# Gate and dt products from unsplit FP32 weights, all low parts on VectorE, and more places for prefetched weights

**Trace summary.** One profiled execution on the slowest core, in us unless ns is written; L12 is line 12 of the kernel. 1 busy time (PEld: TensorE's weight loads), 2 busy tenths in 40 slices (PEclk: granted clock), 3 DMA queues, 4 the chain that ended last, 5 costly groups with the idle time before them and its releaser, 6 DMA issues.

```text
span 613.1 us, 9660 instructions; the slowest of 8 cores (609.2 to 613.1 us)
## 1 busy us (share of the span) xinstructions
PE 524.2 (86%) x3745; PEld 416.5 (68%) x3745; DVE 410.7 (67%) x834; ACT 300.1 (49%) x568; POOL 102.8 (17%) x103
## 2 busy tenths in 40 slices
PE   6998999999999999999999999999999853333333
PEld 5988988788988888888888887886798541000000
DVE  3799899957869766766666668345495165945443
ACT  5669467667977545454544458354644112200001
POOL 2231120112000002200000000052211243243320
PEclk8999999999999999999999999999999995555555
DMA  7784562235422767777765661999848999999993
GB/s 226 248 264 160 173 219 104 86 122 171 138 104 88 241 218 238 219 247 243 237 229 181 177 202 37 291 306 330 279 168 257 311 344 336 326 336 339 340 335 111
DMA packets 33712, 137.68 MB, mean 225 GB/s; under 512 B 4004, under 2 KB 4532, under 8 KB 29572
## 3 DMA queue, kind: packets, MB, share of 16 engines
q1 hardware_dynamic: 28082, 101.71, 52.1%
q0 software_dynamic: 5376, 35.28, 17.0%
q10 hardware_dynamic: 210, 0.09, 0.1%
HBM read 136.92 MB, written 0.13 MB: 224 GB/s over the span
## 4 chain that ended last, share of the span: by engine, by line
PE 60%; DVE 15%; DMA 15%; ACT 3%; issue 2%; POOL 2%; DVEq 0%; POOLq 0%; ACTq 0%
PE AO L2072 27%; PE Y L2072 27%; DMA held<-in_experts,expert 8%; DVE CV L1312 7%; DVE wl L1176 4%; DMA held<-in_experts,last_rows 3%; PE M L2072 3%; DMA fin_g<-in_post 2%; DMA X<-in_x 1%; DMA raw<-in_stream 1%; POOL held L2055 1%; DVE equal_j L1786 1%; ACT wh L658 1%; PE M L2164 1%; PE M L2517 0%
## 5 line engine op out<-in xcount | busy, mean ns | idle before, releaser
L2072 PE MATMUL AO<-xhl,wh 128*128 128x256 f32 (+2 forms) x832 | 202.6, 323 | 2.1 <-ACT QK L744 0.8
L1176 DVE TENSOR_TENSOR wl<-raw,wh 128x1024 fp32r<-128x1024 f32 x112 | 142.2, 1274 | 56.2 <-ACT wh L658 55.5
L2072 PEld LDWEIGHTS AO<-xhl,wh 128*128 128x128 f32 x832 | 139.0, 191 | 16.2 <-issue 4.5
L658 ACT CAST wh<-raw 128x1024 fp32r<-128x1024 f32 x123 | 128.8, 1053 | 42.2 <-PE Y L2072 40.4
L2072 PE MATMUL AO<-xhl,wl 128*128 128x256 f32 (+1 forms) x544 | 149.4, 284 | 0.0
L2072 PEld LDWEIGHTS AO<-xhl,wl 128*128 128x128 f32 x544 | 103.2, 190 | 2.8
L2072 PE MATMUL Y<-held,spread 128*32 128x256 f32 x256 | 34.5, 634 | 60.1 <-DVE spread L1879 60.1
L2072 PEld LDWEIGHTS Y<-held,spread 128*32 128x32 f32 x256 | 6.5, 140 | 87.8 <-DVE spread L1879 87.8
L1870 DVE CUSTOM_DVE_ANT_0 dot_junk<-held,XR 128x1024 f32<-128x1024 f32 x32 | 39.2, 1226 | 34.9 <-DMA held<-in_experts,expert 33.6
L1312 DVE SCALAR_TENSOR_TENSOR CV<-UP,colp,CV 128x256 f32<-128x256 f32 x120 | 59.4, 548 | 1.2 <-ACT CV L763 0.9
L1953 POOL TENSOR_TENSOR wl<-raw,wh 128x1024 fp32r<-128x1024 f32 x11 | 27.9, 2540 | 150.1 <-ACT wh L658 150.1
(11 more groups left out here) (377 smaller groups left out, 820.1 us busy)
## 6 DMA issues: line engine op xcount, KB each, us to landing
raw<-in_stream SPq DMA_DIRECT2D x128, 512.0 KB, 4.5
early<-in_stream SPq DMA_DIRECT2D x34, 512.0 KB, 7.0
normed<-in_stream SPq DMA_DIRECT2D x11, 512.0 KB, 9.0
wide_raw<-in_stream SPq DMA_DIRECT2D x8, 512.0 KB, 17.5
rowg<-in_post SPq DMA_DIRECT2D x3, 512.0 KB, 5.1
X<-in_stream SPq DMA_DIRECT2D x3, 512.0 KB, 7.8
X<-in_x SPq DMA_DIRECT2D x2, 512.0 KB, 7.9
memx<-in_mem SPq DMA_DIRECT2D x1, 1024.0 KB
```

The source lines that it names most:

```text
L658: nc.scalar.copy(split_parts(b)[0], place).then_inc(split_hi, 1)
L1176: nc.vector.tensor_tensor(low, weights(b)[0], high.bitcast(F32), ALU.subtract).then_inc(split_lo, 1)
L2072: return nc.tensor.matmul(o, a, b, start=start, stop=stop)
```

**Old kernel.**

| What | Before |
|---|---|
| profiled execution, time / span of the slowest core | 615.1 / 613.1 us |
| spans of the eight cores | 609.2 to 613.1 us |
| PE, DVE, ACT, POOL busy | 524.2, 410.7, 300.1, 102.8 us |
| 30 to 60 us: PE / DVE busy, DMA share | 26.61 / 29.39 us, 0.67 |
| 90 to 120 us: PE / DVE busy, DMA share | 29.46 / 29.83 us, 0.26 |
| 400 to 415 us: PE / DVE busy, DMA share | 15.00 / 8.41 us, 1.01 |
| 430 to 460 us: PE / DVE busy, DMA share | 30.00 / 20.91 us, 0.67 |
| 460 to 520 us: PE / DVE busy, DMA share, clock | 43.05 / 29.17 us, 0.98, 0.86 |
| 520 to 613 us: PE / DVE busy, DMA share, clock | 31.86 / 49.75 us, 0.88, 0.50 |
| 455 to the end: bytes moved / by the software queue | 47.09 / 35.26 MB |
| `gain_row` and `fin_g`, issued from 482.30 us, to landing | 9.2 and 9.1 us |

**Reference program.**

```python
# first block: x (256 x 1024)
h = rms_norm(x, g); z = h @ w_in          # a, g, q, k, v and f_logit (8 columns)
u = silu(layer_norm(causal_depthwise_conv(a * sigmoid(g), conv_w, conv_b)))   # 31 taps
att = forgetting_attention(q, k, v, log_sigmoid(f_logit + b_forget))          # 8 heads of 64
x = x + rms_norm(concatenate([u, att]) @ w_out)
x = x + rms_norm(memory_cross_attention(rms_norm(x), rms_norm(mem)))
x = x + rms_norm(square(relu(rms_norm(x) @ w_up)) @ w_down)
# second block: 16 meta rows put ahead, 272 rows
proj = rms_norm(h) @ w_in                 # z, xbc, dt_raw (24 columns), sc_b, sc_c, sc_x
xbc = silu(causal_dwconv(xbc, w) + b); dt = softplus(dt_raw + dt_bias)
a = dt * A                                # decay_in = exp(segsum(a)), 24 heads
y = ssd_scan(xs, dt, A, B, C) + d_skip * xs; y = rmsnorm(y * silu(z))
h = h + concatenate([y, sc_b * causal_dwconv(sc_c * sc_x)]) @ w_out
s = (rms_norm(h) @ w_q) . sub_keys        # 8 heads, top 16 of 128 x 128 experts
h = h + sum_k gate_k * gelu(h . expert_u[k]) * expert_v[k]; out = rms_norm(h)
```

**Patch.**

- The forget gate's and dt's products take the FP32 weights as they are (`colp`): 16 products of the high and the low rows on four column groups of PE, summed when they are turned.
- All low parts are made by DVE, in the same order.
- A segment sum does both halves of the heads in turn; in the first source (16 rows) they are on different column groups.
- The own weights have 31 places instead of 26, five of them held by tiles of shorter life; the conv inputs `XB` held are 4 instead of 8, and the taps of the first pair move ahead of the dt steps.
- `gain_row` and `fin_g` are fetched after the decay products, not after the scan's; the scores wait for the keys alone.

```diff
-PAIR_AT = (4, 5, 6, 8, 10)
-XB_HELD = 8
-OWN_FETCHES = {8: 5, 9: 1, 10: 2, 11: 3, 12: 3, 13: 2, 14: 2}
+PAIR_AT = (4, 6, 8, 10)
+XB_HELD = 4
+OWN_FETCHES = {8: 6, 9: 1, 10: 2, 11: 3, 12: 3, 13: 2, 14: 2}
...
-        early = [at(f"early{n}", [P, BLK], o) for n, o in enumerate([22080 + 4096 * n for n in range(7)] + [115744, 126976])]
+        early = [at(f"early{n}", [P, BLK], o) for n, o in enumerate([22080 + 4096 * n for n in range(7)] + [115744, 126976, 8768])]
         normed = [at(f"normed{n}", [P, BLK], 63520 + 4096 * n) for n in range(4)]
+        behind_b = at("behind_b", [P, BLK], 92960)
+        behind_skip = [at(f"behind_skip{n}", [P, BLK], 106528 + 4096 * n) for n in range(2)]
...
         own_place = [(early[n][:, :], s, had) for n, (s, had) in enumerate((
-            (x_in[0], 16), (x_in[1], 16), (gain_in, 16), (mem_in, 16), (par_in, 16), (f_ln, 1), (thin_hi, 1), (thin_lo, 1),
-            (conv_done, 1)))]
-        own_place += [(X[:, 1, :], ln_xc, 1)]
+            (x_in[0], 16), (x_in[1], 16), (gain_in, 16), (mem_in, 16), (par_in, 16), (f_ln, 1), (thin_hi, 0), (thin_lo, 0),
+            (conv_done, 1), (row_in, 16)))]
+        own_place += [(X[:, 1, :], ln_xc, 1), (X[:, 0, :], ln_silu, CT)]
         own_place += [(normed[n][:, :], s, had) for n, (s, had) in enumerate(((f_z, 2), (ln_sum, 2), (conv_first, 4), (meta_in, 16)))]
         own_place += [(raw[:, s, :], landed[s], 16 * (C0 // SLOTS)) for s in range(SLOTS)]
         own_place += [(wide_raw[n][:, :], s, had) for n, (s, had) in enumerate((
             (ln_sq, 1), (ln_var, 1), (ln_rstd, 1), (ln_y, 1), (rowg_in, 48), (line_hi, 1), (line_lo, 1), (eps_in, 1)))]
-        own_turn_of = tuple(range(14)) + tuple(range(14)) + tuple(range(10)) + (11, 12, 13) + (14, 15, 16, 17)\
-            + (18, 22, 19, 23, 20, 24, 21, 25) + (0, 1, 2, 3, 4, 5, 6)
+        own_place += [(behind_b[:, :], ln_hi, CT)]
+        own_place += [(behind_skip[n][:, :], s, 4) for n, s in enumerate((ln_lo, norm_turned))]
+        own_turn_of = tuple(range(16)) + (0, 1, 2, 3, 4, 5, 6, 11, 7, 8, 9, 10, 13, 14, 15)\
+            + (0, 1, 16, 2, 3, 17, 4, 5, 28, 18, 6, 11, 19, 29, 30, 7, 8, 20, 24, 9, 10, 21, 25, 22, 26, 23, 27, 0, 1)
...
 
             return wh[:, b % SLOTS, :], wl[:, b % SLOTS, :]
 
         def low_part(b):
 
-            if b in POOL_LOWS:
-                return split_pool, POOL_LOWS.index(b) + 1
-            return split_lo, b + 1 - sum(n < b for n in POOL_LOWS)
+            return split_lo, b + 1
 
...
-            return M[:, n % 2, 0:SSD_H // 2 * OWN]
+            first = OWN if n == 1 else 0
+            return M[first:first + source(n // 2), n % 2, 0:SSD_H // 2 * OWN]
 
...
+                elif own_turn_of[w] >= FROM_SKIP:
+                    sp.wait_ge(mm_done, SRC)
+                elif own_turn_of[w] >= FROM_B:
+                    sp.wait_ge(cb_prod, 1)
...
-                if j >= XB_HELD and j % 4 == 0:
-                    act.wait_ge(xconv, 3 * (j - 4))
+                if j >= XB_HELD and j % 2 == 0:
+                    act.wait_ge(xconv, 3 * (j - XB_HELD) + 6)
...
-                if b in POOL_LOWS:
-                    return
                 dve.wait_ge(split_hi, b + 1)
                 high, low = split_parts(b)
...
-            nc.vector.tensor_tensor(thin_l[:, :], colp[:, COL["w_f"]:COL["w_f"] + THIN], thin_h[:, :].bitcast(F32),
-                                    ALU.subtract).then_inc(thin_lo, 1)
             LAG = (0, 5, 13, 17)
...
-
-                pool.wait_ge(split_hi, b + 1)
-                high, low = split_parts(b)
-                nc.gpsimd.tensor_tensor(low, weights(b)[0], high.bitcast(F32), ALU.subtract).then_inc(split_pool, 1)
-
             pool.wait_ge(tile_ss, 2)
...
-            split(POOL_TILES[2])
...
-            pool.wait_ge(w_used, C0)
-            pool.dma_start(keys[:, :, :], keys_in).then_inc(late_rows, 16)
+            pool.dma_start(gain_row[:, :], post_gains[3].partition_broadcast(P)).then_inc(late_rows, 16)
+            for q in range(QUADS):
+                pool.dma_start(fin_g[quarter(q), :], post_gains[4][QW * q:QW * q + QW].partition_broadcast(OWN))\
+                    .then_inc(late_rows, 16)
             pool.wait_ge(peer_consts, 2)
...
+            group_root(0)
+            pool.wait_ge(w_used, C0)
+            pool.dma_start(keys[:, :, :], keys_in).then_inc(fox_in, 16)
             pool.wait_ge(peer_consts, 4)
             group_root(1)
-            pool.wait_ge(y_prod, 2)
-            pool.dma_start(gain_row[:, :], post_gains[3].partition_broadcast(P)).then_inc(late_rows, 16)
-            for q in range(QUADS):
-                pool.dma_start(fin_g[quarter(q), :], post_gains[4][QW * q:QW * q + QW].partition_broadcast(OWN))\
-                    .then_inc(late_rows, 16)
...
-            def thin(at, width, n):
-
-                o = M[0:width, 1, 0:n]
-                for kt in range(KT):
-                    e = slice(at + width * kt, at + width * kt + width)
-                    mm(o, thin_h[:, e], xh[:, kt, 0:n], kt == 0, False)
-                    mm(o, thin_l[:, e], xh[:, kt, 0:n], False, False)
-                    ins = mm(o, thin_h[:, e], xl[:, kt, 0:n], False, kt == KT - 1)
+            def thin(name, width, n):
+
+                pe.wait_ge(par_in, 16)
+                for half in range(2):
+                    for rows in (xh, xl):
+                        for q in range(QUADS):
+                            kt = QUADS * half + q
+                            o = COL[name] + width * kt
+                            ins = mm(M[OWN * q:OWN * q + width, 1, 0:n], colp[:, o:o + width], rows[:, kt, 0:n].bitcast(F32),
+                                     half == 0 and rows is xh, half == 1 and rows is xl)
                 ins.then_inc(thin_prod, 1)
 
-            def thin_turn(i, outs, width):
+            def thin_turn(i, outs, picks):
 
                 pe.wait_ge(thin_out, i + 1)
                 for o, r, c in outs:
-                    ins = nc.tensor.transpose(o, thin_t[0:width, c:c + r], ident[0:width, 0:width])
+                    ins = mm(o, thin_t[:, c:c + r], picks, True, True)
                 return ins
 
...
-            def seg(n):
-
-                c = n // 2
+            def seg(c):
+
                 r = source(c)
-                if n >= 2:
-                    pe.wait_ge(seg_exp, n - 1)
+                if c:
+                    pe.wait_ge(seg_exp, 2 * c)
                 for j in range(c, SRC):
-                    ins = mm(seg_bank(n)[0:r, :], (later if j == c else ones)[0:source(j), 0:r],
-                             RA[0:source(j), j, half_heads(n), :].rearrange("p h l -> p (h l)"), j == c, j == SRC - 1)
-                ins.then_inc(seg_prod, 1)
+                    for n in (2 * c, 2 * c + 1):
+                        ins = mm(seg_bank(n), (later if j == c else ones)[0:source(j), 0:r],
+                                 RA[0:source(j), j, half_heads(n), :].rearrange("p h l -> p (h l)"), j == c, j == SRC - 1)
+                ins.then_inc(seg_prod, 2)
 
...
-                    pe.wait_ge(late_rows, 96)
+                    pe.wait_ge(fox_in, 16 * 3)
```

More of the change, by code:

```diff
@@ L216, in build @@
         junk = at("junk", [P, D], 75808)
-        XB = at("XB", [P, XB_HELD, 3 + TM], 8768)
+        XB = at("XB", [P, XB_HELD, 3 + TM], 13152)
         YO = at("YO", [P, GW], 17568)
@@ L248, in build @@
         SCO = at("SCO", [P, LISTS, KEYS], 0)
-        gain_row = at("gain_row", [P, D], 8768)
+        gain_row = at("gain_row", [P, D], 2304)
         XR = at("XR", [P, D], 12864)
@@ L271, in build @@
         keys = at("keys", [P, 16, KEYS], 0, base=xh_at)
-        rep_of = at("rep_of", [P, QUADS, P], 8192, base=xh_at)
+        rep_of = at("rep_of", [P, QUADS, P], 6400)
         fin_y = at("fin_y", [P, QW], 10240, base=xh_at)
@@ L276, in build @@
         QT = at("QT", [P, 16, OWN], 14336, base=xh_at)
-        XQ = at("XQ", [P, QW], 0, base=x_at)
-        fin_g = at("fin_g", [P, QW], 1024, base=x_at)
+        XQ = at("XQ", [P, QW], 0, base=choice_at)
+        fin_g = at("fin_g", [P, QW], 1024, base=choice_at)
         query_g = at("query_g", [P, KT, OWN], 2048, base=x_at)
@@ L287, in build @@
         THIN = KT * (FOX_H + SSD_H)
-        thin_h = at("thin_h", [P, THIN], 0, F32R, base=choice_at)
-        thin_l = at("thin_l", [P, THIN], 4 * THIN, F32R, base=choice_at)
-        thin_t = at("thin_t", [SSD_H, TM], 8 * THIN, base=choice_at)
+        thin_t = at("thin_t", [P, TM], 0, base=choice_at)
         landed = [sem(f"landed{s}") for s in range(SLOTS)]
-        split_hi, split_lo, split_pool = sem("split_hi"), sem("split_lo"), sem("split_pool")
+        split_hi, split_lo = sem("split_hi"), sem("split_lo")
         w_used = sem("w_used")
@@ L395, in build @@
         EARLY = len(early)
-        FROM_RAW, FROM_SPLIT = EARLY + 5, EARLY + 5 + SLOTS
+        FROM_RAW, FROM_SPLIT, FROM_B, FROM_SKIP = EARLY + 6, EARLY + 6 + SLOTS, EARLY + 6 + 3 * SLOTS, EARLY + 7 + 3 * SLOTS
```

(77 more changed lines are left out.)

**Forecast.** The prediction took DVE to bound the first 120 us, PE the second block's wide stage, and DMA the time from about 455 us. Savings of 4 + 3 + 0.9 + 3, about 11 us, gave 604.5 us, range 597 to 611.

**After the run.** New time over old: 0.9895, so faster.

The changed kernel takes 609.77 us (median of four runs, 608.09 to 610.61) against 615.84 us of the kernel before beside it: ratio 0.9895, 95% interval 0.9869 to 0.992. That is 6.1 us faster, where 11 us had been forecast.

What follows compares the result with a forecast made beforehand.

Steps and rivals of the forecast that it cites:

- A GpSimd split holds up DVE: First 120 us: each GpSimd split stretches the DVE operation beside it by 2.1 us; a DVE low part costs 1.14 to 1.2.
- Its worth in time: First stage: some five of eight early low parts lie in DVE's part of the chain, about 0.9 us each, 4 us.
- The dt product: Second block's wide stage, set by PE: 16 unsplit products on four column groups take 2.0 instead of 3.0 us, saving 1.
- The forget gate's product: Where DVE is the limit: its saving on PE counts for little.
- The first sums: Wide stage: first two segment sums, 4.27 us, halve by alternating on two column groups, saving 2.1 us.
- The strongest counter-case: Stretches are DVE's own: early low parts add 9 us, four held conv inputs some 3; about 624 us, no chance given.
- The gain rows: Before the scores: the 0.9 us wait for the late rows goes, as they are fetched earlier.
- Bytes ahead of the gathers: From about 455 us: moving 0.6 MB gain rows and some 1.4 MB weights earlier saves up to 6 us, counted as 3.

**Why the forecast had the direction and missed the size.**

The changed kernel took 609.8 us against 615.8 us, 6.1 us less. The forecast was 604.5 us, with 597 to 611 us as the range; the time lies near its upper end. It was a sum of 11 us: 4 in the first stage, 1 by the dt product, 2 by the segment sums, 0.9 by gain rows fetched earlier, 3 by bytes moved ahead of the gathers. Only the sums came as computed.

**The main cause of the gain is that two limits were eased, each in its own stage:** DVE's taps and splits in the first block, freed of GpSimd's splits, and PE's dt product and first sums in the wide stage. With the low parts moved to DVE alone the kernel took 612.8 us, with the new products and sums alone 612.9 and 613.2, with both 611.7. The traces say it more sharply: the mean core ended 2.3 us earlier with the first, 2.5 us with the second, 5.0 us with both and 5.9 us with the whole change. The rest, to 609.8 us or 1.0 us of the mean core, came with the transfers; the intervals of these two times overlap.

**A GpSimd split holds up DVE: right, the price per split read from one case.** The forecast took 2.1 us for each (a split on DVE took 3.29 instead of 1.21 us at 75 us of the kernel before), while the low part itself costs DVE 1.22 us. In the traces of all eight cores one DVE operation beside each of the eight early splits is stretched, by 1.2 to 2.7 us; of the three splits of the second block two stretched nothing, as DVE was idle. Without GpSimd's splits the 120 taps fell from 59.4 to 50.5 us. The Trainium skill, "SBUF — State Buffer", section "SBUF: two separate sides", has a shared port pair that a GpSimd operation or a DVE operation with two SBUF inputs locks for a whole instruction while the other waits. The traces agree in that one DVE operation is held beside a split of 2.4 to 3.0 us and the others keep their times. Who has to start first they do not settle: on five cores a held DVE split had started 0.4 us before GpSimd's, by the records, and was stretched by 2.7 us all the same.

**Its worth in time: mis-sized, 4 us forecast, 2.2 to 2.9 measured** (start of the dt product, mean of eight cores: 383.4 to 384.2 us in the five kernels with the low parts on DVE, 386.4 us before and 386.5 with the products alone). The term counted five exchanges at 0.9 us as if DVE went on being the limit. DVE's own saving was nearly that, by luck: on the slowest core the eight early splits stretched DVE by 13.4 us in all and eight low parts cost it 9.8 us, so 3.7 us, or 0.5 us for each of eight and not 0.9 us for each of five. But DVE did not stay the limit: in the chain of work from 20 to 135 us DVE's taps and splits fell from 55% to 19% on the slowest core, and PE, at 30.0 of 30 us busy from 60 to 90 us already before, set the pace from 58 us on. What DVE saved beyond that was slack; this last step is read from the chains and no run tests it.

**The dt product: mis-sized, 1 us forecast, 0.6 measured.** The product itself fell from 3.01 to 1.96 us as forecast; its turn, left out of the sum, rose from 0.24 to 0.71 us. The forget gate's product gave nothing, as forecast: with the products alone the dt product started at 386.5 us. **The first sums: right**, 4.27 to 2.15 us.

**Not in the sum at all: 1.1 us lost in the wide stage.** The eleventh low part, that of the last wide block, now stands in DVE's order ahead of the decay products. Its high part is not there yet, DVE idles 3.5 us, and the decay products start 8.4 us behind the correlation product instead of 3.7; PE then waits. With that one operation moved behind them, the distance to the scan's first product was 17.8 us again instead of 18.8. That kernel took 607.8 us; its mean core ended 2.0 us earlier, of which this wait is 1.1. The forecast priced the low part by its length, 1.2 us; its cost was the wait it imposed on what stands behind it. The strongest counter-case had feared that four conv inputs held instead of eight make PE wait some 3 us; they cost nothing that a trace shows: from the dt product to the correlation product it is 52.8 us with four as with eight, and up to the scan 18.8 us with both.

**The gain rows: mis-sized, 0.9 us forecast, 0.4 measured at the scores, but more than a wait of the old kernel.** Before, PE waited 0.9 us in front of the scores on the mean core. But 0.35 us of this stay in the changed kernel, where the scores wait for ScalarE's copy of the turned queries, so only 0.5 us were the rows'. (Another 0.3 us is hidden by the lower clock of one die in the changed kernel's trace.) With PE's work shortened and the rows left where they were, the wait grew to 2.3 us: their landing was a second limit right behind the first. So this part of the change earned little of its own and kept what the others had won; with it the scores start 1.5 us earlier than without (487.4 against 488.9 us).

**Bytes ahead of the gathers: the step that failed, 3 us forecast, 1.3 measured** (first gather to end, 115.2 to 114.0 us), and all of it comes without this part of the change too: with the transfers as before and all else changed it is 113.4 us. The argument took "DMA busy throughout from 455 us" to mean that a byte there is time, and counted half of it. It did not hold across the first gather: once the weights came earlier, the queue was empty from 486 to 494 us and the bandwidth was lost waiting for the choice of experts. And the 1.4 MB that had been left went through while the gathers started up, so that by the line through all cores a megabyte cost 1.0 us and not 3.0.

What stays open: the slope of 1.0 us per MB is a line through scattered cores (correlation 0.51), and kernels with nothing left differ by 0.6 us among themselves. Something else goes with that stretch: in the two kernels with nothing left the four cores of one die, whose query products run on for 7 to 15 us behind the first gather, took 114.7 and 114.4 us to the end, the four of the other die, done after 3 us, 113.3 and 112.3 us. Die and late query products are not separated; why is not settled.

**What to carry to other kernels.**

Before a saving on the busiest engine is summed, look at how much slack the next engine has in that same stretch: here PE stood behind DVE, and the landing of the gain rows behind PE, and each took part of the gain. An operation moved into an in-order engine costs not only its length but the wait for its own input, paid by whatever is ready behind it; place it by when its input arrives. A saturated DMA queue is worth emptying only if what follows can start earlier: bytes in front of a transfer that must wait for a decision, or that fit in its ramp, cost less than their transfer time (here 1.0 us a megabyte, not 3.0).

**What the runs showed beyond this.**

While the gathers start, PE issues its query products in groups of two or three with gaps that no wait explains, though weights and inputs are there. The kernel after, slowest core, PE timeline:

```profile
495.43 0.46 PE L2055 MATMUL AO<-wide_raw,query_g 128*32 128x128 f32 x3 [0.42 <-issue]
496.20 0.42 PE L2055 MATMUL AO<-wide_raw,query_g 128*32 128x128 f32 x3 [0.32 <-issue]
497.00 0.33 PE L2055 MATMUL AO<-wide_raw,query_g 128*32 128x128 f32 x2 [0.37 <-issue]
```

The last query product ended at 508.4 us here, and at 492.1 us on two cores, 3 us after their first gather was issued and before the engines were full. Whether it moves the end is open. One core with the gaps (last query product at 501.7 us) took 112.8 us from its first gather to the end, no more than the fastest without them (112.9 us); but the other three with gaps took 114.8 to 115.6 us, the other two without 113.4 and 114.1 us. All four with gaps are of one die. The cause was not tried.

Four column groups ran 16 FP32 products of 272 columns in 2.0 us; two column groups halved the sums of 384 columns (4.27 to 2.15 us), and sums that fill all 128 columns took 2.58 and 1.29 us before and after alike.
